# An own order of units for each engine, placed by an event model, and PSUM banks given to whichever unit begins

### What is the reference?

```python
for l in range(4):
    shift1, scale1, g1, shift2, scale2, g2 = split(silu(c) @ w_mod[l] + b_mod[l], 6)   # the context has its own
    h = rms_norm(x) * (1 + scale1) + shift1
    if l % 2 == 0:      # pooling over tokens || attention (two key heads, window 128, 256 context keys, sink)
        u, q, k, v = split(h @ w_in)
        y = concat(multiscale_pool(u), window_attention(rope(q), rope(k), v, kc, vc, sink)) @ w_out
    else:               # conformer convolution
        a1, a2 = split(h @ w_pw1)
        y = swish(layer_norm(depthwise_conv31(a1 * sigmoid(a2)))) @ w_pw2
    x = x + g1 * y
    x = x + g2 * (relu((rms_norm(x) * (1 + scale2) + shift2) @ w1[l]) ** 2 @ w2[l])
out = rms_norm(x)       # x: 2048 tokens x 1024; the context (256 tokens) is carried through layers 0 and 1
```

### Which lines change?

Every kind of unit becomes a stream with its own order, and `needs` lists what each unit waits for. `Plan` runs an event model with a table of durations when the kernel is built: whenever an engine is free in the model, it begins a unit that is ready. TensorE takes the first stream in the order of `streams()` whose head is ready and has banks; the other engines take the head that was ready first. So each engine has an order of its own. A unit gets the banks that have been free longest at its begin in the model; banks 0 and 1 are kept for scores from an even layer's first score to its last, and numerators, denominators and statistics take any two others. The two halves of a gate product (Ag, A) and of the convolution's eviction (Bi, Bq, By) become units of their own. The MLP of an even layer now takes both of its first two hidden slices tile by tile, as an odd layer did. A load waits for the last user of each kind, RB and TMP buffers are also given out by the model, and some explicit waits are added that the single list implied. Arithmetic, tiles and slabs stay.

```diff
-    if l % 2 == 0:
-        seq = [(e, t) for e in range(2) for t in tl[:-1]] + [(e, tl[-1]) for e in range(2)]
-    else:
-        seq = [(e, t) for t in tl for e in range(2)]
-    return seq + [(e, t) for e in range(2, 8) for t in tl]
+    return [(e, t) for t in tl for e in range(2)] + [(e, t) for e in range(2, 8) for t in tl]
...
+    s = {k: [] for k in ("st", "rp", "S", "pv", "sc", "mod", "B", "proj", "bd", "out", "C", "A", "s2", "s1")}
...
+US = {"PE": {"s1": 1.73, "s2": 0.87, "mod": 0.95, "st": 1.73, "K": 1.73, "Q": 1.73, "rp": 0.25, "V": 2.1, "U": 1.73, "bd": 1.55, "sc": 0.45,
+             "pv": 0.8, "fold": 0.25, "O": 1.73, "Ag": 1.73, "A": 1.73, "B": 2.1, "S": 0.5, "C": 1.73},
...
+        def usable():
+            kept = {0, 1} if any(0 < scores[l] < total for l, total in SCORES.items()) else set()
+            return [b for b in free_banks if b not in kept]
...
+                    if e == "PE":
+                        n = banks_of(u)
+                        if k == "sc":
+                            if not (0 in free_banks and 1 in free_banks):
+                                continue
+                        elif n > len(usable()):
+                            continue
+                        best = (0, k)
+                        break
...
+                    key = t + LATER.get((e, u[0]), 0.0)
+                    if e == "ACT" and TABLE_OF.get(u[0], table) != table:
+                        key += 1.3
+                    if best is None or key < best[0]:
+                        best = (key, k)
...
+                if e == "PE" and banks_of(u):
+                    n = banks_of(u)
+                    if k == "sc":
+                        got = [0, 1]
+                        scores[u[1]] -= 1
+                    else:
+                        got = sorted(usable(), key=lambda b: free_banks[b][1])[:n]
+                    self.bank[u] = got
+                    self.before[u] = [free_banks.pop(b)[0] for b in got]
...
-            for u in ORDER:
-                k = u[0]
-                if k not in PE_UNITS:
-                    continue
-                l = u[1]
-                if u in TABLE.before:
-                    for part, was in enumerate(TABLE.before[u]):
+            for u in PLAN.order["PE"]:
+                k, l = u[0], u[1]
+                if u in PLAN.bank:
+                    for was in PLAN.before[u]:
                         if was is not None:
                             e.wait_ge(*emptied(*was))
```

More of the change, by code:

```diff
@@ L48, in tile_of_block, with blocks_of @@
     return CTX if b >= 16 else b // 4
+def blocks_of(ti):
+    return [16, 17] if ti == CTX else list(range(4 * ti, 4 * ti + 4))
 def q_blocks(l):
-    return [b for ti in tiles_of(l) for b in ([16, 17] if ti == CTX else range(4 * ti, 4 * ti + 4))]
+    return [b for ti in tiles_of(l) for b in blocks_of(ti)]
 def key_blocks(b):
@@ L95, in norm_units @@
[L95 to L119, removed]
@@ L122, in mlp_units @@
[L122 to L142, removed]
@@ L145, in even_units @@
[L145 to L219, removed]
@@ L222, in pv_units @@
[L222 to L230, removed]
-    segs = tiles_of(l)
[L232 to L253, removed]
@@ L256, in raw_order @@
[L256 to L263, removed]
-    k = u[0]
[L266 to L271, removed]
-    if k == "Be" and u[2] > 0:
-        return ("lnp", u[1], u[2] - 1, u[3])
-    if k == "C" and u[3] == 0:
-        return ("lnp", u[1], u[2], 7)
-    return None
@@ L279, in order @@
-def order():
-    late = deque()
-    seen = set()
-    n = 0
-    for u in raw_order():
-        need = first_need(u)
-        while need is not None and need not in seen:
-            v = late.popleft()[1]
-            seen.add(v)
-            yield v
-        seen.add(u)
-        yield u
-        if u[0] in PE_UNITS:
-            n += 1
-        if u[0] == "s2" and u[3] == 7 and SEQ[u[1]][u[2]][0] == 7:
-            ti = SEQ[u[1]][u[2]][1]
-            if ti in normed(u[1] + 1, 0):
-                late.extend((n + 3, v) for v in norm_units(u[1] + 1, 0, ti))
-        if u[0] == "K" and u[1] == 0 and u[2] in (0, 1, 2):
-            late.extend((n + 1, ("sq", 0, 0, u[2] + 1, a)) for a in range(4))
-            late.extend((n + 5, v) for v in norm_units(0, 0, u[2] + 1))
-        if u[0] in ("O", "C") and u[3] == 7:
-            ti = u[2] if u[0] == "O" else tiles_of(u[1])[u[2]]
-            late.extend((n + 1, ("sq", u[1], 1, ti, a)) for a in range(4))
-            late.extend((n + 6, v) for v in norm_units(u[1], 1, ti))
-        if u[0] == "lna":
-            late.extendleft((n, ("lnp", u[1], u[2], c)) for c in reversed(range(8)))
-        if late and late[0][0] <= n and u[0] in PE_UNITS and u[0] != "S":
-            v = late.popleft()[1]
-            seen.add(v)
-            yield v
-    while late:
-        yield late.popleft()[1]
@@ L316, with c_chunk, dwk, right @@
-ORDER = list(order())
+NORMS = []
+for _l in range(DEPTH):
+    NORMS += [(_l, 0, _t) for _t in normed(_l, 0)] + [(_l, 1, _t) for _t in normed(_l, 1)]
+NORMS += [(DEPTH, 0, _t) for _t in range(4)]
+def c_chunk(si, j):
+    return j if si % 2 == 0 else (3 - j // 2) * 2 + j % 2
+def dwk(u):
+    return (0 if u[1] == 1 else 40) + 8 * u[2] + u[3]
+def right(l, si):
+    segs = tiles_of(l)
+    return si + 1 if segs[si] != CTX and si + 1 < len(segs) else si
+CONV = [(l, si, c) for l in (1, 3) for si in range(len(tiles_of(l))) for c in range(8)]
@@ L321, in pair, with roped, slab_of @@
+EVEN = [(l, ti) for l in (0, 2) for ti in tiles_of(l)]
+STEPS = [(l, b, i) for l in (0, 2) for b in q_blocks(l) for i in range(len(key_blocks(b)))]
+STEP = {x: n for n, x in enumerate(STEPS)}
+ROPED = [(l, ti, c) for l in (0, 2) for ti in range(4) for c in (-1, 0, 1, 2, 3)]
+ROPE = {x: n for n, x in enumerate(ROPED)}
+def roped(x):
+    l, ti, c = x
+    return ("K", l, ti) if c < 0 else ("Q", l, ti, c)
 def pair(l, k):
     return 2 * ((k + 3 * (l // 2)) % 5)
-def slabs_of(u):
+def slab_of(u):
@@ L344, in slabs_of @@
         return ("o", l, u[3] // 4)
-    if k == "A":
+    if k in ("Ag", "A"):
         return ("pw1", l, u[3] // 2)
@@ L378, in slot_of, with streams @@
     return pair(l, 3) + slab[3] % 2, 1
-class Table:
+def streams():
+    s = {k: [] for k in ("st", "rp", "S", "pv", "sc", "mod", "B", "proj", "bd", "out", "C", "A", "s2", "s1")}
+    s["st"] = [("st",) + n for n in NORMS]
+    s["mod"] = [("mod", l, j) for l in range(DEPTH) for j in range(12)]
+    for l in (0, 2):
+        for ti in normed(l, 0):
+            q = [("Q", l, ti, c) for c in range(4)] if ti in tiles_of(l) else []
+            u = [("U", l, b) for b in blocks_of(ti)] if ti in tiles_of(l) else []
+            kv = [("K", l, ti), ("V", l, ti)]
+            s["proj"] += kv + q + u if ti in (CTX, 0) else kv + u + q
+        s["bd"] += [("bd", l, b) for b in q_blocks(l)]
+        s["out"] += [("fold", l, oh, g) for oh in range(2) for g in range(4)]
+        s["out"] += [("O", l, ti, oc) for ti in tiles_of(l) for oc in range(8)]
+    s["rp"] = [("rp",) + x for x in ROPED]
+    s["sc"] = [("sc",) + x for x in STEPS]
+    s["pv"] = [("pv",) + x for x in STEPS]
+    for x in CONV:
+        s["A"] += [("Ag",) + x, ("A",) + x]
+        s["B"].append(("B",) + x)
+        s["S"].append(("S",) + x)
+        s["C"].append(("C",) + x)
+    for l in range(DEPTH):
+        for i in range(len(SEQ[l])):
+            s["s1"] += [("s1", l, i, hc) for hc in range(4)]
+            s["s2"] += [("s2", l, i, oc) for oc in range(8)]
+    return s
@@ new lines, with slab_users @@
+STREAMS = streams()
+PE_UNITS = {u[0] for x in STREAMS.values() for u in x}
+def slab_users():
+    users = {}
+    for l in range(DEPTH):
+        for k in ("mod0", "proj", "out", "A", "C", "mod", "s1", "s2"):
+            if k == "mod0":
+                part = [u for u in STREAMS["mod"] if u[1] == l == 0]
+            else:
+                part = [u for u in STREAMS[k] if u[1] == (l + 1 if k == "mod" else l)]
+            for u in part:
+                if slab_of(u):
+                    users.setdefault(slab_of(u), []).append(u)
+    return users
@@ new lines, with slot_histories @@
+USERS = slab_users()
+HOLD = {("mod", 0, j): ("Q", 0, 1 + (j - 4) // 4, (j - 4) % 4) for j in range(4, 12)}
+def slot_histories():
+    inside, count = [None] * 10, [0] * 10
+    number, displaced = {}, {}
+    for slab in USERS:
+        at, size = slot_of(slab)
+        count[at] += 1
+        number[slab] = count[at]
+        displaced[slab] = [x for x in dict.fromkeys(inside[at:at + size]) if x]
+        inside[at:at + size] = [slab] * size
+    return number, displaced
+LOAD_NO, DISPLACED = slot_histories()
@@ new lines, in load_behind, with sided @@
+def load_behind(slab):
+    last = {}
+    for old in DISPLACED[slab]:
+        for u in USERS[old]:
+            last[u[0]] = u
+    out = list(last.values())
+    return out + ([HOLD[slab]] if slab in HOLD else [])
+def sided():
```

(269 more changed lines are left out.)

532 lines of the change are left out of this document (323 added, 209 removed).

### Where does the old version spend its time?

How to read it: one execution, slowest core, us unless ns; L and a number is a source line. 1 busy time by engine, 2 the same in 40 slices (tenths; PEclk the granted TensorE clock), 3 DMA queues, 4 the chain that set the end, 5 groups by cost and what they waited for, 6 DMA issues and landing times.

```text
span 3485.0 us, 52378 instructions; the slowest of 8 cores (3467.4 to 3485.0 us)
## 1 busy us (share of the span) xinstructions
PE 3084.1 (88%) x18160; PEld 1414.5 (41%) x18160; DVE 1893.9 (54%) x2896; ACT 1189.4 (34%) x1732; POOL 254.3 (7%) x262
## 2 busy tenths in 40 slices
PE   3778899999988887999998888899999796799997
PEld 1323354554443343455553333344443332344443
DVE  2334356666744455566667444566665445556666
ACT  3445621111543454211126445311125344321113
POOL 1211310000000000000000011200000000000000
PEclk9889999999999998999999999999999998899998
DMA  9343025443234542453432020264432364031212
GB/s 192 69 73 49 1 39 85 73 72 51 36 75 92 115 97 40 61 85 61 66 50 37 13 37 1 37 97 73 73 61 54 88 128 87 13 50 32 47 25 97
DMA packets 210971, 220.79 MB, mean 63 GB/s; under 512 B 13088, under 2 KB 183584, under 8 KB 210720
## 3 DMA queue, kind: packets, MB, share of 16 engines
q0 software_dynamic: 143136, 147.97, 28.2%
q1 hardware_dynamic: 67584, 69.47, 7.7%
HBM read 347.96 MB, written 17.40 MB: 105 GB/s over the span
## 4 chain that ended last, share of the span: by engine, by line
PE 73%; DVE 8%; ACT 7%; issue 6%; DMA 4%; POOL 1%; SPq 1%; DVEq 0%; ACTq 0%; POOLq 0%
PE ps L717 26%; PE ps L725 25%; PE ps L835 3%; PE ps L874 2%; PE ps L737 2%; PE ps L857 2%; PE ps L746 2%; PE ps L844 2%; PE ps L847 2%; PE ps L767 2%; ACT P L934 1%; DVE X L1012 1%; PE ps L803 1%; DMA g<-gscratch 1%; DMA wr<-w_in 1%
## 5 line engine op out<-in xcount | busy, mean ns | idle before, releaser
L717 PE MATMUL ps<-H,wr 128*128 128x512 bf16 (+1 forms) x4608 | 982.1, 371 | 32.9 <-ACT H L925 24.3
L725 PE MATMUL ps<-hid,wr 128*128 128x512 bf16 (+1 forms) x4608 | 973.7, 368 | 18.0 <-ACT yb L964 7.6
L1012 DVE SCALAR_TENSOR_TENSOR X<-ps,MODV,X 128x512 f32<-128x512 f32 (+1 forms) x1152 | 804.1, 718 | 95.7 <-PE ps L725 34.2
L899 ACT ACTIVATE RB<-ps 128x512 f32<-128x512 f32 (+1 forms) x576 | 328.1, 571 | 1289.9 <-PE ps L717 1279.4
L1006 DVE TENSOR_TENSOR hid<-RB 128x512 bf16<-128x512 f32 (+1 forms) x576 | 385.3, 671 | 693.3 <-ACT RB L899 693.0
L717 PEld LDWEIGHTS ps<-H,wr 128*128 128x128 bf16 x4608 | 451.3, 99 | 535.7 <-issue 61.0
L725 PEld LDWEIGHTS ps<-hid,wr 128*128 128x128 bf16 x4608 | 447.4, 98 | 511.4 <-issue 36.5
L934 ACT ACTIVATE P<-ps 128x1024 bf16<-128x1024 f32 x160 | 162.7, 1017 | 170.8 <-PE ps L803 170.5
L904 ACT ACTIVATE H<-X 128x1024 bf16<-128x1024 f32 (+1 forms) x164 | 158.6, 995 | 120.1 <-DVE X L1020 87.4
L925 ACT ACTIVATE H<-TMP,AB 128x512 bf16<-128x512 f32 (+1 forms) x200 | 135.7, 685 | 167.3 <-DVE TMP L1046 167.2
L874 PE MATMUL ps<-H,wh 128*128 128x512 bf16 (+1 forms) x576 | 150.3, 411 | 38.8 <-ACT H L986 31.5
(11 more groups left out here) (102 smaller groups left out, 2053.6 us busy)
## 6 DMA issues: line engine op xcount, KB each, us to landing
wr<-w POOLq DMA_DIRECT2D x64, 1024.0 KB, 9.2
wr<-w_mod POOLq DMA_DIRECT2D x48, 1024.0 KB, 8.9
g<-gscratch SPq DMA_DIRECT2D x256, 135.0 KB, 3.2
wh<-pw POOLq DMA_DIRECT2D x22, 512.0 KB, 7.7
X<-xT SPq DMA_DIRECT2D x4, 2048.0 KB, 19.5
wr<-pw POOLq DMA_DIRECT2D x8, 1024.0 KB, 8.4
gscratch<-gst SPq DMA_DIRECT2D x64, 128.0 KB, 1.8
outT<-outb SPq DMA_DIRECT2D x16, 512.0 KB, 2.8
```

Source lines behind the costliest of these rows:

```text
L717: mm = e.matmul(ps[0][:, 0:n], w[:, c, hc * 128:(hc + 1) * 128], H[:, c, t0:t0 + n], start=c == 0, stop=c == 7)
L725: mm = e.matmul(ps[0][:, 0:n], w[:, c, oc * 128:(oc + 1) * 128], HID[i % 2][:, c, 0:n], start=c == 0, stop=c == 3)
L899: e.activation(RB[r][:, 0:n], PS[TABLE.bank[u][0]][:, 0:n], AF.Relu).then_inc(act["s1"], 1)
L1012: e.scalar_tensor_tensor(x, PS[TABLE.bank[u][0]][:, 0:n], gate(l, 1, oc, s), x, ALU.mult, ALU.add).then_inc(dve["s2"], 1)
```

### What were the times without the change?

| | |
|---|---|
| Time, median of 3 runs | 3491.33 us (3487.14 to 3706.34) |
| Profiled execution, its own time | 3486.58 us |
| Its span | 3485.0 us (cores 3467.4 to 3485.0) |
| TensorE busy | 3084.1 us, 88% |
| VectorE, ScalarE, GpSimd busy | 54%, 34%, 7% |
| Chain that ended last | TensorE 73%, VectorE 8%, ScalarE 7%, issue 6%, DMA 4% |

### Faster or slower?

Run time went down by 7.3%.

The changed kernel took 3230.79 to 3237.29 us. Against the kernel before the ratio is 0.9268, 95% interval 0.9246 to 0.9291: 7.3% faster, about 255 us. In some runs the cores of one die or both ran at a lower clock and took longer (two of the changed kernel's, 3350.93 and 3560.98 us), and ranges and ratios leave such runs out, while the one time given for an experiment is the median of all its runs.

What follows compares the result with a forecast made beforehand. TensorE bounds the kernel, busy 3084.1 of 3485.0 us. 120 us from four waits plus 40 for the clock, less 30 of new waits, make 130 us net: about 3360 us, range 3240 to 3495.

Steps and rivals of the forecast that it cites:

- term for new waits: Across the kernel: durations differing from the model's table and a fixed order behind late units cost 30 us.
- term for the clock: TensorE's work, in two early stretches and similar later attention and convolution dips: less idle time wins 40 us by clock.
- share of the four waits that it named: TensorE's waits for exponentials, bf16 copy, squares and normalised output, 199 us together: 60% won, 120 us.
- the start: The kernel's start, limited by transfers: its 53.1 us wait for modulation weights was left out of the gain.
- two stretches at 0.83 and 0.84: From 87 to 261 us, at those granted clocks: 128 us of TensorE work, about 20 us lost to the clock.
- six banks in place of three: During attention the other units get six banks, not three; no separate size given.
- the way to a slower result: Early-spent filler, bare norms, in-order queues: four layers at some 40 us more, about 3520 us; slower by over 2%: 0.14.
- filler for TensorE: The MLP goes wherever nothing more urgent is ready, filling TensorE's waits by better interleaving; part of the 120 us.

### Why was the prediction right in direction and half of the size?

The forecast was 3360 us, 130 us less than before; the kernel took 3231 to 3237 us, about 255 us less, and so ended 3 to 9 us below the lower end of the stated range, 3240.

The main cause of the outcome is that ScalarE and VectorE no longer take their work in the order of the one list, which was TensorE's. With the orders of TensorE, ScalarE and VectorE all put back, the kernel took 3446.84 us (ratio 0.9893); with TensorE's alone put back, 3325.34 us (0.9521). So 3.7 of the 7.3 points, about 130 us, are the two other engines' orders, with the turns of two kinds of buffers (RB, for evictions, and TMP, for norm products) that went back together with them; the two engines, and these buffers, were not tried one by one. TensorE's own order, with the MLP's sequence, gives another 2.5 points, about 90 us (0.9521 to 0.9268); the rest, 1.1 points or about 37 us, is with banks, loads, and SyncE's and GpSimd's orders. Of that rest the banks are worth some 20 us under TensorE's old order (0.9578 with the old banks) and nothing where the event model made all orders for them (0.9247 with the old banks); what the other parts of it are worth was not tried one by one.

This is a ladder taken in one direction. In the other, with the change's TensorE order but ScalarE and VectorE in a list placed by the old counts, the kernel took 3550.04 us, 1.6% slower than before: TensorE's order is worth something only where the other engines' orders fit it. That list is an adaptation of the old rules, so its exact size says little.

The profiled executions are 251.1 us apart, and the forecast had 130. Of the 121 us that it missed, 59 are in its term for new waits, 34 in its term for the clock (all of the busy time counted) and 25 in its share of the four waits that it named; 3 are in the start.

Point by point:

- That TensorE bounds the kernel and only its idle time and the clock could be won: right. 176.8 us less idle and 74.3 us less busy are the 251.1 us between the spans of the two profiled executions.
- That four waits (for exponentials, the bf16 copy, squares, the normalised output) would lose 60%, 120 us: the waits were the right ones, the size too small. Behind the first 200 us they were 180.4 us before (57.2, 53.2, 38.5, 31.5) and 35.3 after (24.9, of which 10.1 at the numerators, none, 10.4, none): 145 us, or 80%.
- That new waits would cost 30 us: the sign of the sum was wrong. Such waits came, 32.3 us for the convolution's input on its way through memory alone (22.7 to 55.0 us), but others that had not been counted went, such as the 24.3 us of the MLP for its norm. Idle behind the start fell by 173.8 us, so apart from the four all other waits together gave 29 us back.
- That the clock would give 40 us: too small. Busy time fell by 74.3 us, and about 60 of them are the clock. The forecast took 20 us from two stretches at 0.83 and 0.84 and doubled it, but most of the loss lay elsewhere: TensorE was busy at the lower of its two levels for 229.6 us before and 110.0 after, where the same products take about twice as long (427 in place of 216 ns), so an estimated 115 us were lost before and 55 after. TensorE's busy time went with its idle time from run to run: 3096.0 us busy beside 452.5 idle with the list by old counts, 3084.1 beside 400.9 in the kernel before, 3067.2 beside 377.5 with all three old orders, 3033.8 beside 294.7 with TensorE's old order, 3009.8 beside 224.1 with the change.
- That the start would stay: right. In the first 200 us TensorE was idle for 85.6 us before and 82.5 after; the wait for modulation weights became one for the squares of the first tiles.
- That six banks in place of three would feed attention: wrong. With the old banks, and orders made for them, nothing was lost (3234.07 us). That an MLP sequence tile by tile matters was not claimed, and its undoing (3224.93 us) lost nothing.
- That in-order queues would hold each other up and the norms stand bare, the way to a slower result: it did not come with the changed kernel, but it is real. It is what the kernel before suffered from: over its 160 exponentials 138.8 us passed between the end of the scores and the exponential, up to 5.09 us at once, and for 36.6 of them ScalarE stood idle at another step that was not ready; after, it is 88.7 us and 2.3.

The mechanism in the forecast was too narrow: it spoke of filler for TensorE, while half of the gain came with the orders of engines that are busy for 54% and 34% of the span. The rows to read were ScalarE's waits for steps that others had not finished: 100.8 us for VectorE's LayerNorm product, 55.8 for VectorE's denominators and 38.9 for GpSimd's norm product in the kernel before, 7.0, 16.7 and 28.8 after. In 19.2 of the 31.5 us in which TensorE waited for the normalised output, ScalarE stood in the first of these. ScalarE's longest wait of this kind, 167.2 us for VectorE's norm product, would have misled: none of it falls into TensorE's 71.9 us for exponentials, and only 39.6 us of it into any idle time of TensorE.

### What carries over to other kernels?

An engine with much idle time can still hold the bound engine if its fixed order puts a step that is not ready ahead of one that is: look at what that engine waits for in the moments when the bound engine waits for it, and not at its longest wait over the whole span. Order each engine by readiness and change the orders together; one engine's good order with the others' old ones can lose. Count the clock as well: here each 100 us of idle time taken from TensorE gave some 40 us of busy time back (74.3 beside 176.8), most of it by the clock.

### What did the runs show of the hardware that was not expected?

The share of the clock in the gain. Of 251.1 us, 74.3 came without any matmul less, an estimated 60 of them from a mean granted clock that rose from 0.953 to 0.975; from 87 to 261 us of the kernel before, with TensorE idle for 46 of 174 us, the means were 0.83 and 0.84, and from 523 to 610 us, where it was never idle, 1.00; the records hold only the two levels, 1.2 and 2.4 GHz, at which products of 512 columns begin 427 and 216 ns apart. The Trainium skill, "TensorE: Matmul & The Clock Gate", section "HAM oscillation — how this bites in real kernels", describes a clock that falls when TensorE keeps waiting; here the waits were mostly for other engines and only partly for transfers, and the clock fell too (0.83 and 0.84).

And the number of banks: in even layers three for all units outside attention's own steps, against six, made no difference that can be measured once every engine had an order made for them (ratios 0.9247 and 0.9268, intervals overlapping), and 0.6 point under TensorE's old order (0.9578 and 0.9521).
